# Sparse-attention trunk: tile copies and a high part moved to ScalarE, key buffers doubled, norm shifts and output transposes reordered

## The diff under test

- `p_turned`, the copy of the turned attention weights to `PPT`, goes from VectorE to ScalarE, ahead of `p_out` of the job before.
- The high part `AHh` of the gated convolution is cast by ScalarE; VectorE takes the low part in the next slot (`gate_b_rest`).
- `PRE` is 18 instead of 10 gate products ahead of the first job; the slots hold 168 in place of 176.
- The transposes and the store of the convolution's state stand behind the convolution's output product.
- The cache attention copies keys into eight buffers (`KTX`) in place of four. Two `gb` products of the second group move, ScalarE casts the weights after the exponential of a `gb` chunk, and GpSimd makes the fifth `gb` low part one step earlier.
- The shifts of two norms run without a weight cast between them. The last layer's last norm leaves out the high and low parts, which nothing reads.
- The first two output tiles are turned and stored behind the last mean, the others chunk by chunk behind the last shifts; VectorE copies one of them and the sync engine stores it.

```diff
@@ -97,8 +97,8 @@
 ROWS = (P, P, P, P, GRP * 16)
-PRE = (10, 3, 3)
-SLOT_FILL = [6 if j % 17 in (2, 8, 14) else 5 for j in range(len(JOBS))]
+PRE = (18, 3, 3)
+SLOT_FILL = [4 if j % 17 == 1 else 5 for j in range(len(JOBS))]
 GA_FILL = (4, 4) + (2,) * 22 + (6, 6)
@@ -238,7 +238,7 @@
         MT = [at(f"MT{i}", [P, R], F32, off_u + 2240 * i) for i in range(4)]
-        NAT = [at(f"NAT{i}", [P, DM], F32, off_u + 4096 * i) for i in range(2)]
+        NAT = [at(f"NAT{i}", [P, DM], F32, off_u + 4096 * i) for i in range(3)]
         ST = [sb(f"ST{s}", [P, KC, P], F32) for s in range(2)]
@@ -255,6 +255,7 @@
         PS_S = at("PS_S", [P, KEYS_S], F32, off_m)
+        KTX = KTR + [at(f"KTX{i}", [P, 512], F32, off_m + 2048 * i) for i in range(4)]
         O_S = at("O_S", [P, KV_W], F32, off_m + 8320)
@@ -364,7 +366,10 @@
                                                                 sem("ln_var"), sem("ln_sd"), sem("ln_norm"), sem("ln_aff"))
-        y_t, y_e, out_y = sem("y_t"), sem("y_e"), [sem(f"out_y{i}") for i in range(2)]
+        y_t, y_e, y_d, out_y = sem("y_t"), sem("y_e"), sem("y_d"), [sem(f"out_y{i}") for i in range(3)]
+        YT = [(16 + P * j, P) for j in range(4)] + [(RP, RS)]
+        y_bank = (PS[0], PS[1], PS[0], PS[1], PB[:, 0:2, :])
@@ -453,6 +458,9 @@
+            sp.wait_ge(y_d, 1)
+            sp.dma_start(a["o_y"][0, 3 * P:4 * P, :], NAT[0][:, :]).then_inc(out_y[0], 16)
@@ -532,9 +540,9 @@
                 gather(6)
+                gb_rest(4)
                 v_read(0, 1)
                 gather(7)
-                gb_rest(4)
                 v_read(0, 2)
@@ -892,9 +900,8 @@
                         counts(j)
-                        gate_products(3)
+                        gate_products(SLOT_FILL[j] - 2)
                         counts(j)
-                        gate_products(SLOT_FILL[j] - 5)
                     else:
@@ -931,6 +934,10 @@
+                pe.wait_ge(cso_ready, l + 1)
+                pe.transpose(PB[:, 0, 0:P], CSO[:, 0:16, :].rearrange("p r c -> p (r c)"), ident[:, :])
+                pe.transpose(PB[0:16, 0, P:2 * P], CSO[:, 16:18, :].rearrange("p r c -> p (r c)"),
+                             ident[:, :]).then_inc(cso_t, 1)
                 gb_products(KC)
@@ -971,7 +978,7 @@
                             mm = pe.matmul(PB[32 * b4:32 * b4 + 32, c, :],
-                                           QP[:, 4 * g + b4, n].rearrange("p h s -> p (h s)"), KTR[b4][:, :],
+                                           QP[:, 4 * g + b4, n].rearrange("p h s -> p (h s)"), KTX[4 * (q % 2) + b4][:, :],
                                            start=(n == 0), stop=False)
@@ -985,7 +992,7 @@
                             k_transposes(t)
-                            if g == 1 and q % 2 == 1 and t == 4 * q + 3:
+                            if g == 1 and q in (1, 3) and t == 4 * q + 3:
                                 gb_products(1)
@@ -1024,7 +1031,7 @@
-                    gb_products((6, 4)[g])
+                    gb_products(6)
                     pt_transposes(0)
@@ -1121,18 +1128,27 @@
             half_mean(4 * DEPTH - 1)
+            pe.wait_ge(half_ed, DEPTH * 24)
+            pe.wait_ge(ln_aff, (DEPTH * 4 - 1) * KC)
+            def y_transpose(t, c):
+                c0, n = YT[t]
+                return pe.transpose(y_bank[t][0:n, c // 4, P * (c % 4):P * (c % 4) + P], X[:, c, c0:c0 + n], ident[:, :])
+            for t in range(2):
+                for c in range(KC):
+                    tr = y_transpose(t, c)
+                tr.then_inc(y_t, 1)
             half_var(4 * DEPTH - 1)
-            for t, (c0, n) in enumerate([(16 + P * j, P) for j in range(4)] + [(RP, RS)]):
-                if t == 0:
-                    pe.wait_ge(half_ed, DEPTH * 24)
-                    pe.wait_ge(ln_aff, (DEPTH * 4 - 1) * KC)
-                if t == 1:
-                    pe.wait_ge(ln_aff, DEPTH * 4 * KC)
-                if t >= 2:
-                    pe.wait_ge(y_e, t - 1)
-                for c in range(KC):
-                    tr = pe.transpose(PS[t % 2][0:n, c // 4, P * (c % 4):P * (c % 4) + P], X[:, c, c0:c0 + n], ident[:, :])
-                tr.then_inc(y_t, 1)
+            pe.wait_ge(y_e, 2)
+            for c in range(KC):
+                pe.wait_ge(ln_aff, (DEPTH * 4 - 1) * KC + c + 1)
+                apart(pe, started)
+                for t in range(2, 5):
+                    tr = y_transpose(t, c)
+                    if c == KC - 1:
+                        tr.then_inc(y_t, 1)
@@ -1174,12 +1190,13 @@
-            def ln_shift(q, c0, c1):
+            def ln_shift(q, c0, c1, parts=True):
                 h, j = q % 2, q // 2 % 2
                     x, b = X[:, c, RH * h:RH * h + RH], PL[:, 16 * j + 8 + c:16 * j + 9 + c]
-                    act.activation(AXh[:, c, RH * h:RH * h + RH], x, ACT.Identity, bias=b)
+                    if parts:
+                        act.activation(AXh[:, c, RH * h:RH * h + RH], x, ACT.Identity, bias=b)
                     act.activation(x, x, ACT.Identity, bias=b).then_inc(ln_aff, 1)
@@ -1371,6 +1388,11 @@
                             gate_h(u)
+                        if u % 3 == 2:
+                            c = u // 3
+                            act.wait_ge(cy_done, l * KC + c + 1)
+                            apart(act, started)
+                            act.copy(AHh[:, c, :], CY[:, :]).then_inc(cy_high, 1)
@@ -1402,6 +1424,18 @@
+                def p_turned(j):
+                    r = JOBS[j][1]
+                    m = ROWS[r]
+                    full = (KW[r] // P) * m
+                    act.wait_ge(pp_t, jobs + j + 1)
+                    if j >= 2:
+                        act.wait_ge(op_mm, jobs + j - 1)
+                        apart(act, started)
+                    if KW[r] % P:
+                        act.copy(PPT[j % 2][0:KW[r] % P, full:full + m], PB[0:KW[r] % P, 2, full:full + m])
+                    act.copy(PPT[j % 2][:, 0:full], PB[:, 2, 0:full]).then_inc(pp_e, 1)
                 def p_out(j):
@@ -1416,13 +1450,23 @@
                 p_norm(1)
+                p_turned(0)
                 gate_ends(PRE[0] + PRE[1], PRE[2])
                 for j in range(len(JOBS)):
+                    if j + 1 < len(JOBS):
+                        p_turned(j + 1)
                     p_out(j)
                     gate_ends(slot_at(j), SLOT_FILL[j])
+                apart(act, started)
+                with act.Fori(0, 4) as i:
+                    for s in range(2):
+                        evac(s, l * USES[s] + i + phase_use(s, CONV), l * SLOT_USES[s] + i + slot_use(CONV),
+                             lambda: act.copy(halves(BB[:, bass.ds(i * 2 + s, 1), :].rearrange("p o r -> p (o r)")),
+                                              PS[s][:, :, 0:RH]))
@@ -1433,24 +1477,26 @@
                               CSN[0:16, 1, :]).then_inc(out_c, 16)
...
-                def gb(u):
+                def gb_evac(u):
                     s = u % 2
-                    high(s, use(s, phase_use(s, GB) + u // 2 + 1), s, l * SLOT_USES[s] + slot_use(GB) + u // 2 + 1)
                     act.wait_ge(mm_done[s], l * SLOT_USES[s] + slot_use(GB) + u // 2 + 2)
                     act.activation(halves(GE[:, :]), PS[0][:, :, 0:RH], ACT.Exp, scale=-1.0).then_inc(evac_done[s], 1)
+                def gb_tail(u):
+                    s = u % 2
+                    high(s, use(s, phase_use(s, GB) + u // 2 + 1), s, l * SLOT_USES[s] + slot_use(GB) + u // 2 + 1)
                     act.wait_ge(evac_done[s], l * PAIR_USES + slot_use(GB) + u // 2 + 2)
                     act.activation(GE[:, :], GE[:, :], ACT.Identity, bias=one[:, 0:1]).then_inc(inv_done, 1)
+                def gb(u):
+                    gb_evac(u)
+                    gb_tail(u)
@@ -1458,11 +1504,14 @@
                             act.wait_ge(kt_t, l * 64 + 32 * g + t + 1)
-                            if t >= 4:
-                                act.wait_ge(kt_mm, l * 16 + 8 * g + t // 4)
+                            if t >= 8:
+                                act.wait_ge(kt_mm, l * 16 + 8 * g + t // 4 - 1)
+                            if g == 0 and t == 4:
+                                act.wait_ge(masks_ready, l + 1)
                             if g == 1 and t == 0:
                                 act.wait_ge(pv_mm, l * 10 + 5)
-                            act.copy(KTR[t % 4][:, :], k_bank(t)).then_inc(kt_e, 1)
+                                apart(act, started)
+                            act.copy(KTX[t % 8][:, :], k_bank(t)).then_inc(kt_e, 1)
@@ -1486,9 +1535,11 @@
                         o_columns(0)
-                        k_copies(10, 22)
-                        gb(5)
-                        k_copies(22, 32)
+                        k_copies(10, 26)
+                        gb_evac(5)
+                        k_copies(26, 28)
+                        gb_tail(5)
+                        k_copies(28, 32)
                     act.wait_ge(ls_max, l * 2 + g + 1)
```

(80 more changed lines are left out.)

## The program it belongs to

```python
def _merge_and_ffn(x, attn, cy, bg, ga, gb, w_oa, w_ob, w_o, ln1_g, ln1_b, w_up, w_down, ln2_g, ln2_b):
    branch_a = attn @ w_oa
    branch_b = (bg * cy) @ w_ob
    mix = (jax.nn.sigmoid(ga) * branch_a + jax.nn.sigmoid(gb) * branch_b) @ w_o
    x = _layernorm(ALPHA * x + mix, ln1_g, ln1_b)
    hdn = jnp.square(jax.nn.relu(x @ w_up))
    return _layernorm(ALPHA * x + hdn @ w_down, ln2_g, ln2_b)

    # of each layer in reference(), for the prompt (xp) and in the same way for the sample rows (xs)
        q, k, v, qi, ki, wi, u, bg, ga, gb = _project(xp, w_in[l], pos_p)
        attn = _prompt_attention(q, k, v, qi, ki, wi, topk_p)
        cy, cstate = _short_conv(u, zero_past, conv_w[l])
        xp = _merge_and_ffn(xp, attn, cy, bg, ga, gb, *lw)
        ...
        attn = _sample_attention(q, k, v, qi, ki, wi, cache_k[l], cache_v[l], cache_idx_k[l], page_table, topk_s)
```

## The kernel as it stood

| | before |
|---|---|
| time, median of 3 runs | 2426.01 us (2418.29 to 2428.51) |
| profiled execution: its own time, its span | 2430.07 us, 2428.3 us |
| busy: PE, DVE, ACT, POOL | 2250.4, 1315.1, 812.4, 850.1 us |
| mean granted clock | 0.967 of full speed |
| PE waits for GpSimd's low part of a weight, L597 | 9.3 us, 2 times |
| PE waits for the low part of a norm, L578 | 11.6 us, 8 times |
| one weight cast (L1143), one low part of a norm column (L1701) | 1.047 us, 0.449 us |

### Profiler output for the unedited kernel

One profiled execution on the slowest core, in us unless ns is written; L12 is line 12 of the kernel. 1 busy time (PEld: TensorE's weight loads), 2 busy tenths in 40 slices (PEclk: granted clock), 3 DMA queues, 4 the chain that ended last, 5 costly groups with the idle time before them and its releaser, 6 DMA issues.

```text
span 2428.3 us, 44261 instructions
## 1 busy us (share of the span) xinstructions
PE 2250.4 (93%) x17087; PEld 2093.9 (86%) x17087; DVE 1315.1 (54%) x2258; ACT 812.4 (33%) x1432; POOL 850.1 (35%) x448
## 2 busy tenths in 40 slices
PE   7998998898899999999899999989887999999995
PEld 7987988786679899999898888889664989999995
DVE  3898677742366613223688977668133773223145
ACT  4344333234412513223334533232443143223233
POOL 4422222254345233334433222122453442333340
PEclk9999999999899999999999999989998999999997
DMA  4422211157633222223432222112675231322230
GB/s 135 142 81 67 53 46 51 52 160 232 208 123 103 70 70 86 86 81 85 116 123 64 81 59 61 45 44 63 216 262 180 71 103 53 86 83 82 86 96 37
DMA packets 331208, 239.41 MB, mean 99 GB/s; under 512 B 10649, under 2 KB 310921, under 8 KB 331065
## 3 DMA queue, kind: packets, MB, share of 16 engines
q1 hardware_dynamic: 303624, 152.33, 22.5%
q0 software_dynamic: 21248, 77.07, 9.3%
q10 hardware_dynamic: 6192, 8.01, 1.0%
HBM read 232.42 MB, written 4.96 MB: 98 GB/s over the span
## 4 chain that ended last, share of the span: by engine, by line
PE 60%; DVE 20%; issue 9%; ACT 4%; POOL 2%; DMA 2%; DVEq 1%; ACTq 0%; POOLq 0%
PE PS L597 43%; PE PS L578 8%; PE PS L959 2%; POOL KVB L509 2%; DVE TK L1785 1%; PE PB L973 1%; PE PB L862 1%; DMA KVB<-in_cache_k_dram,IDXH 1%; DVE ROPE L1711 1%; PE PB L835 1%; DVE TK L1808 1%; ACT KTR L1465 1%; DVE ROPE L1713 1%; PE PB L1023 1%; DVE AHh L1663 1%
## 5 line engine op out<-in xcount | busy, mean ns | idle before, releaser
L461 POOL TENSOR_TENSOR WL<-ST,WH 128x1024 fp32r<-128x1024 f32 x290 | 705.3, 2433 | 1351.1 <-ACT WH L1143 1350.5
L597 PE MATMUL PS<-AXh,WH 128*128 128x280 f32 x2656 | 588.2, 303 | 14.0 <-POOL WL L461 9.3
L1143 ACT CAST WH<-ST 128x1024 fp32r<-128x1024 f32 x290 | 303.5, 1047 | 863.2 <-PE PS L597 709.2
L597 PE MATMUL PS<-AXl,WH 128*128 128x280 f32 x2656 | 563.7, 294 | 0.0
L597 PE MATMUL PS<-AXh,WL 128*128 128x280 f32 x2656 | 561.5, 293 | 0.0
L597 PEld LDWEIGHTS PS<-AXh,WH 128*128 128x128 f32 x2656 | 423.0, 191 | 25.2 <-issue 13.3
L597 PEld LDWEIGHTS PS<-AXl,WH 128*128 128x128 f32 x2656 | 427.5, 191 | 0.0
L597 PEld LDWEIGHTS PS<-AXh,WL 128*128 128x128 f32 x2656 | 424.8, 190 | 0.0
L597 PE MATMUL PS<-AHh,WH 128*128 128x280 f32 x1152 | 243.2, 293 | 3.5 <-DVE AHl L2122 3.4
L597 PE MATMUL PS<-AHl,WH 128*128 128x280 f32 x1152 | 243.9, 293 | 0.0
L597 PE MATMUL PS<-AHh,WL 128*128 128x280 f32 x1152 | 242.0, 291 | 0.0
(11 more groups left out here) (288 smaller groups left out, 3250.5 us busy)
## 6 DMA issues: line engine op xcount, KB each, us to landing
ST<-in_w_in_dram SPq DMA_DIRECT2D x114, 512.0 KB, 3.8
ST<-in_w_up_dram SPq DMA_DIRECT2D x64, 512.0 KB, 4.1
ST<-in_w_down_dram SPq DMA_DIRECT2D x64, 512.0 KB, 4.1
ST<-in_w_conv_out_dram SPq DMA_DIRECT2D x16, 512.0 KB, 4.0
ST<-in_w_attn_out_dram SPq DMA_DIRECT2D x16, 512.0 KB, 4.1
ST<-in_w_o_dram SPq DMA_DIRECT2D x16, 512.0 KB, 4.2
XIN<-in_x_prompt_dram ACTq DMA_DIRECT2D x4, 512.0 KB, 8.0
o_y_dram<-NAT ACTq DMA_DIRECT2D x4, 512.0 KB, 2.6
```

Of the source, the lines that this page charges most:

```text
L461: pool.tensor_tensor(WL[slot][:, :, :], ST[s][:, :, :], WH[slot][:, :, :].bitcast(F32), ALU.subtract).then_inc(lo_done[s], 1)
L597: mm = pe.matmul(out[:, h, 0:RH], x[:, k, :], y[:, k, RH * h:RH * h + RH], start=(k == 0 and y is hi and x is WH[slot]), stop=(k == KC - 1 ...
L1143: act.copy(WH[slot][:, :, :], ST[s][:, :, :]).then_inc(hi_done[s], 1)
```

## Timing with the edit

Faster: a run takes 4.1% less time than it did.

| | before | after |
|---|---|---|
| time, median | 2422.15 us (2417.09 to 2428.51, 4 runs) | 2321.20 us (2319.98 to 2325.06, 4 runs) |
| ratio to before, 95% interval | | 0.9585 (0.9555 to 0.9614) |
| profiled execution: span | 2428.3 us | 2318.2 us |
| TensorE busy, idle (span less busy) | 2250.4, 177.9 us | 2207.0, 111.2 us |
| mean granted clock | 0.967 | 0.986 |

The change is 4.15% faster, 101 us by the medians and 110.1 us in the two profiled executions. TensorE lost 66.7 us of idle time, and 43.4 us of busy time for the same work.

A forecast was written before the change was run, and what follows sets the result against it. TensorE sets the pace, so only its waits pay: 20 + 9 + 8 + 10 + 8 + 12 = 67 us, cut to 59 us for waits close behind, giving 2367 us; range 2335 to 2398 us.

The forecast's parts named there:

- The key buffers: Cache attention: eight buffers for four remove most of TensorE's 20.6 us wait for key copies; 10 us counted, gathers close behind.
- The order around the last gate: Earlier low part of the fifth gate weight, with the later casts behind the norm: about 8 us from 9.3 and 11.6.
- VectorE freed of two jobs: Sparse attention: turned tiles and gate's high part leave VectorE, gaining 20 of the counting product's 29.5 us wait.
- a queue of the turned tiles behind ScalarE's weight casts: Sparse attention: 68 jobs each wait 1.05 us, 71 us return, the 20 us go, about 2458 us; chance of slower 0.03.
- Eight gate products moved out of the slots, ahead of the first job: Before the first job: eight more gate products fill a wait of 10.4 us in two layers, worth 9 us.
- The transposes of the convolution's state behind its product: Convolution: state transposes no longer stand in front of its product, where they waited 9.7 us; worth 8 us.
- The end: Kernel's end: less ScalarE work in last shifts 3.5 us, shorter transpose-copy-wait rounds 5, no low parts 3.5; 12 us.

## Afterwards

### Why the prediction was wrong

It forecast 2367 us and a gain of 59 us; the kernel took 2321.2 us, 101 us less than before. The direction was right, the size was not.

**The main cause: TensorE had long waits taken out of two stages, and the granted clock came back with them.** The two stages are the slots of the sparse attention (43.6 us less in two layers) and the cache attention (43.3 us less), together 87 of the 110.1 us between the profiled executions. The step of the prediction that failed is its price for a wait: the idle time alone, 67 us in all, with some taken off, since a move was held to pay only where TensorE stands still. The idle time that went was 66.7 us, but 43.4 us of busy time went too, and no term stood for them. That 67 and 66.7 us agree is luck: the waits for the counts shrank by 7.4 us where 20 were forecast, those for key copies by 16.6 us where 10 were, and those for low parts by 14.0 us where 8 were. The mean granted clock rose from 0.967 to 0.986. The share below full speed was worth 80 us of the span before (0.033 of 2428.3) and 32 us after (0.014 of 2318.2), 48 us less, about the 43.4 us. That a wait costs clock was shown by itself: with six waits of 4.1 us put into the MLP, 24.6 us in all and no work added, the kernel took 2358.3 us, 37 us more, and TensorE was busy 14.6 us longer. Behind the first of these waits the clock was 0.66 and 0.91 of full speed in the next two 4 us stretches, that is at the lower of its two levels, 1.2 GHz, for part of them, and 1.00, 2.4 GHz, after that.

The Trainium skill says in "TensorE: Matmul & The Clock Gate", section "What's actually happening", that the throttled clock is the default and that activity releases it. This case's traces agree, by the 0.66 behind a wait of 4.19 us.

In the kernel before, the clock's part can be read in 4 us stretches of the first layer's cache attention (TensorE's busy time first, the clock after the last instruction count):

```profile
632.00:636.00 4.00, 2.71 (x22) 1.62 (x14) 0.00 (x0) 1.51 (x3) 0.49 (x1) 1.00 0.48 187
636.00:640.00 4.00, 1.44 (x7) 1.47 (x8) 0.00 (x0) 2.87 (x5) 3.08 (x4) 0.73 0.61 186
640.00:644.00 4.00, 4.00 (x18) 1.86 (x16) 0.00 (x0) 0.12 (x1) 2.54 (x2) 0.50 0.90 313
644.00:648.00 4.00, 3.68 (x17) 3.05 (x17) 3.67 (x2) 2.13 (x4) 0.00 (x0) 0.50 0.52 156
648.00:652.00 4.00, 3.24 (x26) 2.10 (x25) 1.33 (x2) 1.58 (x4) 0.00 (x0) 0.99 0.00 0
```

From 640 to 648 us TensorE was busy for 7.68 us at a granted clock of 0.50: work at half speed, of which a row of waits shows nothing. What held it up just before stands in ScalarE's timeline:

```profile
632.91 1.07 ACT L1465 COPY KTR<-PS 128x512 f32<-128x512 f32 x2 [2.60 <-PE PB L973]
635.56 1.04 ACT L1143 CAST WH<-ST 128x1024 fp32r<-128x1024 f32 x1 [1.57 <-PE PS L597]
636.51 0.63 ACT L1451 ACTIVATE GE<-PS 128x560 f32<-128x560 f32 x1
637.18 0.76 ACT L1453 ACTIVATE GE<-GE,one 128x560 f32<-128x560 f32 x1
637.85 1.05 ACT L1465 COPY KTR<-PS 128x512 f32<-128x512 f32 x2
```

The next key copy was not late for want of a buffer. It stood behind a weight cast and two passes of the gate chunk.

Step by step:

- **The key buffers, 10 us.** The prediction counted half of the wait for key copies, since the gathers of keys were held to stand close behind. The size was right: eight buffers alone took 11.3 us off the kernel before, and four put back added 13 us to the changed one. But the cache attention lost 43 us.
- **The order around the last gate, part of a term of 8 us.** This term was mis-sized: with the fifth low part, the gate's products and the cast in the middle of the copies as before, 25.5 us came back, 15.1 us idle and 11.3 us busy. The other part of the term, the norm shifts without casts between them, was not tried alone; the wait for the norms' low parts fell from 11.6 to 6.9 us. The prediction had read the total of the wait for key copies, 20.6 us, and not its longest, 3.1 us, which had another cause and stayed at 3.1 us with eight buffers alone. The gathers of keys did not take the gain back: the waits for them were 8.0 us before and 8.2 us after.
- **VectorE freed of two jobs, 20 us.** The prediction took 20 us of the counting products' 29.5 us of waits for VectorE as gained (a counting product is a step of the samples' threshold search and needs a count from VectorE). The jobs did leave VectorE, and that wait fell to 12.6 us. But with both jobs back on VectorE the kernel took 2322.9 us, the same, since the changed kernel's counting product waits 9.5 us for ScalarE's output copy instead. In all six of these waits the copy stood behind the moved high part and a turned tile, and the high part had waited for VectorE's gated product. The prediction feared a queue of the turned tiles behind ScalarE's weight casts; what came was a queue behind the moved jobs. With the old fill the swap was worth 10 us by the ratios and 14 us by the medians, with intervals that overlap.
- **What shortened the slots most was the place of the gated convolution's high and low parts, which the prediction had no term for.** Moved one slot later in the kernel before, on VectorE and with nothing else changed, they took 28.8 us off, 21.9 us of it in the slots. Before, the cast ran at the end of a slot, and the next maximum and count waited behind it. Here is one on VectorE:

```profile
249.03 1.48 DVE L1663 CAST AHh<-CY 128x560 fp32r<-128x560 f32 x1
250.54 0.74 DVE L1664 TENSOR_TENSOR AHl<-CY,AHh 128x560 fp32r<-128x560 f32 x1
251.20 0.55 DVE L1914 COPY PPT<-PB 128x384 f32<-128x384 f32 x1
251.67 0.68 DVE L1894 TENSOR_REDUCE stp<-PB 128x1 f32<-128x512 f32 x1
```

and GpSimd's subtraction for the next weight beside it:

```profile
247.84 2.36 POOL L461 TENSOR_TENSOR WL<-ST,WH 128x1024 fp32r<-128x1024 f32 x1 [9.16 <-ACT WH L1143]
```

The cast began at 249.03 us and ended at 250.51 us, 0.3 us after GpSimd's instruction (250.20 us); its shortest takes 0.45 us. "SBUF — State Buffer" of the Trainium skill, section "Who interferes with whom", says that a copy or cast on VectorE can use a port pair that it shares with GpSimd, and that whoever issues first has the pair for its whole instruction while the other is blocked. The trace of the kernel before agrees: of its 16 casts, the 12 that ran beside such a subtraction began after it and ended 0.30 to 0.32 us behind it, however long the cast then took (1.46 to 2.50 us), and the four others took 0.45 us. One slot later the 16 casts took 15.1 us in place of 25.9 us, 10.8 us less on VectorE, which bears on TensorE only where TensorE waited for it. How much of the 28.8 us is this and how much the place ahead of the maximum was not told apart; of the total, 8.8 us were idle and 18.5 us busy time.
- **Eight gate products moved out of the slots, ahead of the first job, 9 us.** Not found. With the old fill the kernel took 2316.1 us, if anything less: the products do fill the first wait (11.1 us with the old fill), but the counting products in the slots then wait longer for counts and copies (22.1 us against 11.2 us).
- **The transposes of the convolution's state behind its product, 8 us.** Right in direction, too small by the clock: in front again they cost 13 us by the medians; in the traces 6.4 us idle and 8.0 us busy.
- **The end, 12 us.** Right, in its parts too: from the last norm's first mean to the end it took 10.9 us less. The norm's first half without its parts gave 4.3 us (3.5 forecast, from the first shift to the next squares), the last shifts 3.3 us (3.5), turning, copying and storing behind them 3.2 us (5).

By the medians, the parts undone or done alone make 25.5 us (order in the cache attention), 28.8 us (late parts), 13 us (buffers), 13 us (state transposes) and 8.6 us (fill and swap together); with 10.9 us at the end that is about 100 us, against 101 us measured. By the ratios to the kernel before, the same parts make about 88 us. The parts need not add up, since they share waits and clock, so the close agreement is in part chance.

### What to carry to other kernels

Price a wait of the engine that sets the pace by its length and by the granted clock of the stretches behind it; 4 us stretches with their clock show that cost, and a list of waits does not. Look at the longest wait of a group and at what its releaser did just before, not only at the total: the total named key copies, the longest one a weight cast put between them. Before moving work to another engine, see what then queues there, what the moved work itself waits for, and whether the same work would do no harm a few instructions later on its own engine.

### What the runs showed of the hardware

- A wait of 4.1 us on TensorE in a stretch without other waits cost 6.2 us (37.1 us for six): the products behind it started 0.47 us apart by pairs in place of 0.26 us, for 3.2 to 5.8 us behind each of the six.
- The same cast of 128 x 560 elements took 0.45 to 2.50 us on VectorE, with a median of 1.78 us at the end of a slot and 0.86 us one slot later; on ScalarE it took 0.66 us.
- In the kernel before, each of the 12 casts beside a GpSimd subtraction ended 0.30 to 0.32 us after it; the four others took 0.45 us.
